# Norms of one or two token tiles in one-column steps, one tile scaled by VectorE, and two more banks for eight turned tiles

## The chip, the core and the metric

The kernel runs on one core of a Trainium2 chip. The metric is the device time of the program in microseconds (us), the median of several runs. The engines' names are those of the profile: PE is TensorE (matmuls and transposes; PEld is its weight load), DVE is VectorE, ACT is ScalarE, POOL is GpSimd, SP is SyncE, which issues most of the DMAs. TensorE's clock has two levels, 2.4 and 1.2 GHz; the profile gives the granted one as PEclk, 1.0 and 0.5.

## What is computed

Two transformer-like blocks run one after the other on 512 tokens of width 1024. The change lies at the place where the mixer's output joins the stream and the first feed-forward begins, and in norms of the same kind elsewhere. Of the reference this much matters:

```python
def _standardize(x):
    mu = mean(x); var = mean((x - mu) ** 2)          # over the 1024 features of a token
    return (x - mu) * rsqrt(var + LN_EPS)

def first_block(...):
    ...
    x = _layer_norm(ALPHA * x + (1.0 + g1) * mix, ln1_gain, ln1_bias)   # the outer norm
    h = _standardize(x) * (1.0 + sc2) + sh2                             # the inner norm
    f = _conv_glu_ffn(h, w_ffn_up, w_ffn_conv, b_ffn_conv, w_ffn_down)
    x = _layer_norm(ALPHA * x + (1.0 + g2) * f, ln2_gain, ln2_bias)
    return x

def second_block(x, mem, ...):
    ...                        # attention, convolution, cross attention to mem (256 tokens), MLP
    return rmsnorm(h, norm_final_g)
```

## The kernel before

The 512 tokens are four tiles of 128 (tiles 0 to 3), tokens on the partitions; `x_tok` holds them. The orders of work are written out by hand, one function for each engine (`tensor`, `scalar`, `vector`, `gpsimd`, `sync`); each engine runs its own list in order and waits on semaphores of the others.

**Weights.** Every weight block (128 x 1024) is read by a DMA of SyncE into one of three `raw` slots, rounded by ScalarE into `w_hi` (`high_to`, L1232, two halves of 128 x 512), and the rest `raw - w_hi` is made by GpSimd in `w_lo` (L2455, a two-tensor operation in SBUF, two halves). A product is three matmuls: high by high, high by low, low by high. A `raw` slot is read again only when GpSimd has made the low half of the block in it.

**The stretch of the change.** TensorE ends the mixer with a `tail` over eight banks: tiles 0 and 1 first, then tile 2, then tile 3. VectorE takes tiles 0, 1 and the pair (2, 3) in turn: `add_gated` joins them with the stream, `outer_norm` (tags m0, m1, m2) and `inner_norm` (m0n, m1n, m2n) follow. In a norm, `row_variance` aggregates the statistics (L1754) and writes var + eps (`variance`, L1765); ScalarE takes the root (`act_root`, L1237); `row_inverse` makes 1/root by a reciprocal (L1770) and a Newton step in three operations (L1771 to L1773, in `inverse`), for the inner norm also -mean/root (L1779). These small steps work on `sm`, one column per tile, as SCALAR_TENSOR_TENSOR operations with two tensors in SBUF, and each waits for the one before. L1792 and L1795 then apply an outer norm, with 512 columns.

The inner norm's result is applied by ScalarE: `norm_tiles` takes the root and calls `act_norm` (L1248), which writes x_tok scaled and shifted into `xn2` (in the profile it shows as `branch`, whose memory it shares). For the pair (2, 3) it writes tile 2, then tile 3. Between these, ScalarE's list holds the eight xk blocks: for each the copy of the product into `xkT` (L1536) and the split of a block three further on; the root of m2 stands behind the split made in the fourth of these rounds. TensorE computes these xk products (256 columns) while the norms are made.

**The turning.** When all four tiles of xn2 are there, TensorE turns them: `transpose` (L758) with key ("h2", f) makes, for each of 8 feature tiles f, four 128 x 128 transposes into one bank, taken from the ring `misc` of four banks, [2, 6, 3, 7]. ScalarE and VectorE modulate each turned tile in its bank and split it into `h_hi` (L1271) and `h_lo` (L1743, in `modulated_low`); h_lo frees the bank. Then `feature_pair` (L671 to L673) starts the feed-forward's blocks fg0 and fv0, in banks 0 and 1.

**Other norms of one or two tiles.** `row_inverse` also serves the norm of mem (two tiles), the outer norm after the feed-forward (f0, f1: two pairs) and the last norm (z0: tiles 0 and 1; z1: tile 2; z2: tile 3, in `last_root`). Norms over four tiles go through the same functions.

Of the kernel before, what the change touches and what calls it, by code (L numbers as in the profile page):

```python
# [155 lines left out]
def build(nc, io, out):  # L156
    with ExitStack() as ctx:
# [373 lines left out]
        root = signal("root_set", TAGS)  # L531
        scale_set = signal("scale_set", ["x", "mem", "m0n", "m1n", "m2n"])
        xn_set = signal("xn_set", ["x0", "x1", "x2", "x3", "m0", "m1", "m2", "m3"])
        x_scaled = signal("x_scale_set", 1)
# [256 lines left out]
        def tensor():  # L791
# [216 lines left out]
            ring["acc"], turn["acc"] = [0, 1, 2, 3], 3  # L1008
            ring["misc"], turn["misc"] = [2, 6, 3, 7], 3


            pe.wait_ge(*xn_set["m3"])
            for f in range(KD):
# [263 lines left out]
        def scalar():  # L1277
# [256 lines left out]
            for m in range(KD):  # L1534
# [4 lines left out]
                if m == 3:  # L1539
                    act_root("m2", 2, 2, 0)  # L1540
            norm_tiles("m2", xn2, 2, 2, False)

# [214 lines left out]
        def variance(tag, at_, n, row, eps, rms):  # L1757
            mean, var = mv[:, at_:at_ + n, 0], mv[:, at_:at_ + n, 1]
            v, t_ = sm[:, row, at_:at_ + n], sm[:, row + 2, at_:at_ + n]
            dve.settle()  # L1760
            if rms:
                ve.scalar_tensor_tensor(t_, mean, 1.0, mean, ALU.mult, ALU.mult).then_inc(*dve.step())
                dve.settle().scalar_tensor_tensor(v, t_, eps, var, ALU.add, ALU.add).then_inc(*var_set.up(tag))
            else:
                ve.scalar_tensor_tensor(v, var, eps, var, ALU.add, ALU.max).then_inc(*var_set.up(tag))  # L1765

        def inverse(tag, v, y, t_, done=None):
# [5 lines left out]
            dve.settle().scalar_tensor_tensor(y, t_, 1.5, y, ALU.add, ALU.mult).then_inc(*(done.up(tag) if done else dve.step()))  # L1773

        def row_inverse(tag, at_, n, row, shift=False):
            v, y, t_ = (sm[:, row + i, at_:at_ + n] for i in range(3))
            if shift:
                inverse(tag, v, y, t_)
                dve.settle().scalar_tensor_tensor(t_, mv[:, at_:at_ + n, 0], -1.0, y, ALU.mult, ALU.mult).then_inc(*scale_set.up(tag))  # L1779
            else:  # L1780
                inverse(tag, v, y, t_, scale_set if tag in scale_set.at else None)
# [118 lines left out]
        def vector():  # L1900
# [309 lines left out]
            for n, us in enumerate(((0,), (1,), (2, 3))):  # L2210
# [3 lines left out]
                outer_norm(f"m{n}", us[0], len(us), rows_m, rows1_in, mix_r)  # L2214
                inner_norm(f"m{n}n", us[0], len(us), LN_EPS, False)


# [427 lines left out]
```

## Time and profile before

| | |
|---|---|
| median of 3 runs | 1602.23 us (1602.12 to 1604.11) |
| the profiled execution, first to last instruction | 1604.7 us; no other time of it is recorded |
| TensorE (PE) | 1574.8 us busy, 98% of the span |
| weight loads (PEld) | 1289.5 us, 80% |
| VectorE (DVE) | 753.8 us, 47%, 1333 instructions |
| ScalarE (ACT) | 637.3 us, 40% |
| GpSimd (POOL) | 680.4 us, 42% |
| granted clock of TensorE, mean | 0.992 of full |

The shares are averages over many stages. With TensorE at 98%, time can be won where it waits, where its clock is low, and after its last matmul. The list of waits tells who released whom; the chain of waits follows the last instruction back; a timeline lists the instructions of one engine in order; the windows give the busy time of each engine and the granted clock in a stretch.

### The profile page before, as it was taken

Reading aid. Unit: us, or ns where it says so; the run is one execution under the profiler, and the core shown is the slowest. Engines: PE = TensorE matmul, PEld = TensorE weight load, DVE = VectorE, ACT = ScalarE, POOL = GpSimd, SP = SyncE. Lnnn points to the kernel's source line nnn. Section 1 sums busy time; section 2 is a strip of 40 time slices with the busy share of each in tenths; the row PEclk is TensorE's granted clock in tenths of the full one; section 3 lists DMA queues with packets and bytes.
Section 4 is the critical chain, followed back from the end, with each engine's and each line's share of the span. In section 5 each row is a group of like instructions: output and inputs, shape, how many; then the busy total and the mean of one; then the engine's idle time right before and its main releaser. Section 6 shows DMA issues by size and latency. Waiting matters only on the chain.

```text
span 1604.7 us, 19156 instructions
## 1 busy us (share of the span) xinstructions
PE 1574.8 (98%) x7560; PEld 1289.5 (80%) x7560; DVE 753.8 (47%) x1333; ACT 637.3 (40%) x1145; POOL 680.4 (42%) x518
## 2 busy tenths in 40 slices
PE   7999999999997999999999999999999999999998
PEld 5788867788896888888888887778878888888886
DVE  5999424646586352133308799752442421012203
ACT  3543563453434332233322335672452442224322
POOL 1584233244543544444455464004314444444442
PEclk8999999999999999999999999999999999999999
DMA  9576522278533353333333432002212332333332
GB/s 316 131 114 148 132 79 79 65 224 289 196 92 118 107 171 124 98 101 92 97 123 102 137 105 89 5 14 79 80 39 84 102 103 99 99 93 92 105 94 78
DMA packets 221706, 180.31 MB, mean 112 GB/s; under 512 B 24232, under 2 KB 184360, under 8 KB 221488
## 3 DMA queue, kind: packets, MB, share of 16 engines
q1 hardware_dynamic: 214512, 167.00, 35.8%
q10 hardware_dynamic: 7104, 12.08, 2.2%
q8 instruction: 60, 0.98, 0.2%
q14 instruction: 30, 0.25, 0.1%
HBM read 172.49 MB, written 6.55 MB: 112 GB/s over the span
## 4 chain that ended last, share of the span: by engine, by line
PE 76%; DVE 4%; ACT 2%; POOL 0%; issue 0%; DMA 0%; DVEq 0%; ACTq 0%
PE bank L631 13%; PE bank L632 13%; PE bank L637 13%; PE bank L714 9%; PE bank L713 9%; PE bank L718 9%; PE bank L758 2%; PE bank L1105 1%; PE bank L1076 1%; PE bank L741 1%; PE bank L742 1%; PE bank L743 1%; PE bank L1162 1%; PE bank L967 1%; PE bank L1148 0%; PE bank L1149 0%
## 5 line engine op out<-in xcount | busy, mean ns | idle before, releaser
L2455 POOL TENSOR_TENSOR w_lo<-raw,w_hi 128x512 fp32r<-128x512 f32 (+1 forms) x484 | 646.6, 1360 | 871.6 <-ACT w_hi L1232 871.0
L1232 ACT ACTIVATE w_hi<-raw 128x512 fp32r<-128x512 f32 (+1 forms) x484 | 276.2, 620 | 336.5 <-PE bank L718 255.9
L631 PE MATMUL bank<-h_hi,w_hi 128*128 128x512 f32 x936 | 367.2, 392 | 0.0
L632 PE MATMUL bank<-h_lo,w_hi 128*128 128x512 f32 x936 | 364.3, 389 | 0.0
L637 PE MATMUL bank<-h_hi,w_lo 128*128 128x512 f32 x936 | 250.3, 389 | 0.0
L631 PEld LDWEIGHTS bank<-h_hi,w_hi 128*128 128x128 f32 x936 | 175.7, 188 | 39.0 <-issue 2.4
L632 PEld LDWEIGHTS bank<-h_lo,w_hi 128*128 128x128 f32 x936 | 175.7, 188 | 36.6 <-issue 0.7
L637 PEld LDWEIGHTS bank<-h_hi,w_lo 128*128 128x128 f32 x936 | 175.7, 188 | 36.6
L2282 DVE SCALAR_TENSOR_TENSOR bank<-att_area,cols,bank 128x512 f32<-128x512 f32 x116 | 87.6, 755 | 3.9
L713 PE MATMUL bank<-w_hi,u_hi 128*128 128x512 f32 x224 | 87.1, 389 | 0.0
L714 PE MATMUL bank<-w_hi,u_lo 128*128 128x512 f32 x224 | 87.1, 389 | 0.0
L1815 DVE SCALAR_TENSOR_TENSOR x_tok<-bank,sm,x_tok 128x512 f32<-128x512 f32 x16 | 12.0, 749 | 150.3 <-PE bank L718 79.1
L2407 DVE TENSOR_TENSOR rel<-rel 128x512 f32<-128x512 f32 x32 | 23.1, 722 | 100.8 <-ACT rel L1720 100.8
L718 PE MATMUL bank<-w_lo,u_hi 128*128 128x512 f32 x224 | 68.9, 389 | 0.0
L1834 DVE TENSOR_TENSOR bank<-bank,grow 128x512 f32<-128x512 f32 x24 | 16.6, 691 | 99.9 <-PE bank L718 50.2
L713 PE MATMUL bank<-w_hi,h_hi 128*128 128x512 f32 x160 | 63.1, 395 | 0.0
L714 PE MATMUL bank<-w_hi,h_lo 128*128 128x512 f32 x160 | 62.3, 389 | 0.0
L713 PE MATMUL bank<-w_hi,act_hi 128*128 128x512 f32 x136 | 52.9, 389 | 0.0
L714 PE MATMUL bank<-w_hi,act_lo 128*128 128x512 f32 x136 | 52.9, 389 | 0.0
L2228 DVE TENSOR_SCALAR cv_t<-tmp_f,cols 128x512 f32<-128x512 f32 x22 | 12.0, 546 | 80.8 <-ACT tmp_f L1558 80.8
L718 PE MATMUL bank<-w_lo,h_hi 128*128 128x512 f32 x160 | 49.3, 389 | 0.0
L714 PEld LDWEIGHTS bank<-w_hi,u_lo 128*128 128x128 f32 x224 | 42.1, 188 | 8.7
(439 smaller groups left out, 2639.9 us busy)
## 6 DMA issues: line engine op xcount, KB each, us to landing
raw<-in_w_in SPq DMA_DIRECT2D x57, 512.0 KB, 4.2
raw<-in_w_ffn_up SPq DMA_DIRECT2D x44, 512.0 KB, 3.9
raw<-in_w_up SPq DMA_DIRECT2D x32, 512.0 KB, 4.0
raw<-in_w_down SPq DMA_DIRECT2D x32, 512.0 KB, 3.7
ada_ring<-in_w_ada SPq DMA_DIRECT2D x24, 512.0 KB, 5.8
raw<-in_w_ffn_down SPq DMA_DIRECT2D x20, 512.0 KB, 3.7
raw<-in_w_s_glu SPq DMA_DIRECT2D x16, 256.0 KB, 3.1
raw<-in_w_mlstm_down SPq DMA_DIRECT2D x8, 512.0 KB, 6.7
```

What stands on the lines that cost most here:

```text
L631: te.matmul(ps, wv[0][:, i, :], rh, start=(i == 0), stop=False)
L632: te.matmul(ps, wv[0][:, i, :], rl, start=False, stop=False)
L637: last = te.matmul(ps, wv[1][:, i, :], rh, start=False, stop=(i == kt - 1))
L713: te.matmul(bank[b][:, :], ah, wv[0][:, i, :], start=g == g_first and i == 0, stop=False)
L714: te.matmul(bank[b][:, :], al, wv[0][:, i, :], start=False, stop=False)
L718: last = te.matmul(bank[b][:, :], ah, wv[1][:, i, :], start=False, stop=g == g_last and i == gn - 1)
L758: last = te.transpose(ps[0:s_.shape[1], i * P:i * P + s_.shape[0]], s_, ident[0:s_.shape[0], 0:s_.shape[0]])
L1232: sc.activation(W_HI[SLOT[key]][:, part_], raw[:, RAW_SLOT[key], part_], ACT.Copy).then_inc(*hi_set.up((key, n_)))
L1834: ve.tensor_tensor(z, z, grow[:, s_], ALU.mult).then_inc(*dve.step())
L2282: dve.settle().scalar_tensor_tensor(acc, upad[:, f, j:j + S], w_, acc, ALU.mult, ALU.add).then_inc(*dve.step())
L2407: ve.tensor_tensor(sq, rl, rl, ALU.mult).then_inc(*u_sq.up(m))
L2455: gp_.tensor_tensor(W_LO[s_][:, part_], raw[:, RAW_SLOT[key], part_], W_HI[s_][:, part_].bitcast(F32), ALU.subtract).then_inc(*lo_made.up( ...
```

## The change

Three things change. First, where a norm covers one or two tiles, its small steps become one-tensor operations on one column each (TENSOR_SCALAR): the variance, the three Newton steps (new `column_inverse`, with the factors in another order) and the shift. The second tensor of the old operation becomes a scalar per partition, read from SBUF. Where there are two tiles there are two such operations in place of one; the two don't wait for each other. The reciprocal stays one operation on all columns. Second, tile 3 of xn2 is scaled by VectorE, right after it has made the scales of the pair; ScalarE scales tile 2 alone, and TensorE waits for both. Third, the ring of banks for the eight turned tiles gets banks 4 and 5 as well.

```diff
-        scale_set = signal("scale_set", ["x", "mem", "m0n", "m1n", "m2n"])
-        xn_set = signal("xn_set", ["x0", "x1", "x2", "x3", "m0", "m1", "m2", "m3"])
+        scale_set = signal("scale_set", ["x", "mem", "m0n", "m1n", "m2n", "m3"])
+        xn_set = signal("xn_set", ["x0", "x1", "x2", "x3", "m0", "m1", "m2"])
...
-            ring["misc"], turn["misc"] = [2, 6, 3, 7], 3
+            ring["misc"], turn["misc"] = [2, 6, 3, 7, 4, 5], 5
...
-            pe.wait_ge(*xn_set["m3"])
+            pe.wait_ge(*xn_set["m2"])
+            pe.wait_ge(*scale_set["m3"])
             for f in range(KD):
                 transpose(("h2", f), [xn2[:, t, f * P:(f + 1) * P] for t in range(TT)], h2_lo[f])
...
-            norm_tiles("m2", xn2, 2, 2, False)
+            act_root("m2n", 2, 2, 4)
+            act_norm("m2n", [x_tok[:, 2, :]], [xn2[:, 2, :]], 2, 4, False, ["m2"])
...
+            elif n <= 2:
+                for u in range(n):
+                    ve.tensor_scalar(v[:, u:u + 1], var[:, u:u + 1], eps, var[:, u:u + 1], ALU.add, ALU.max).then_inc(*(var_set.up(tag) if u == n - 1 else dve.step()))
             else:
                 ve.scalar_tensor_tensor(v, var, eps, var, ALU.add, ALU.max).then_inc(*var_set.up(tag))
...
+        def column_inverse(tag, v, y, t_, n, done=None):
+
+            cs = [slice(u, u + 1) for u in range(n)]
+            dve.wait_ge(*root[tag])
+            ve.reciprocal(y, y).then_inc(*dve.step())
+            dve.settle()
+            for c in cs:
+                ve.tensor_scalar(t_[:, c], v[:, c], y[:, c], -0.5, ALU.mult, ALU.mult).then_inc(*dve.step())
+            dve.settle()
+            for c in cs:
+                ve.tensor_scalar(t_[:, c], t_[:, c], y[:, c], 1.5, ALU.mult, ALU.add).then_inc(*dve.step())
+            dve.settle()
+            for c in cs:
+                ve.tensor_scalar(y[:, c], t_[:, c], y[:, c], None, ALU.mult).then_inc(*(done.up(tag) if done and c == cs[-1] else dve.step()))
+
         def row_inverse(tag, at_, n, row, shift=False):
             v, y, t_ = (sm[:, row + i, at_:at_ + n] for i in range(3))
-            if shift:
+            if n <= 2:
+                column_inverse(tag, v, y, t_, n, None if shift or tag not in scale_set.at else scale_set)
+                if shift:
+                    dve.settle()
+                    for u in range(n):
+                        ve.tensor_scalar(t_[:, u:u + 1], mv[:, at_ + u, 0:1], y[:, u:u + 1], -1.0, ALU.mult, ALU.mult).then_inc(*(scale_set.up(tag) if u == n - 1 else dve.step()))
+            elif shift:
                 inverse(tag, v, y, t_)
                 dve.settle().scalar_tensor_tensor(t_, mv[:, at_:at_ + n, 0], -1.0, y, ALU.mult, ALU.mult).then_inc(*scale_set.up(tag))
...
                 inner_norm(f"m{n}n", us[0], len(us), LN_EPS, False)
+            dve.wait_ge(*scale_set["m2n"])
+            ve.tensor_scalar(xn2[:, 3, :], x_tok[:, 3, :], sm[:, 5, 3:4], sm[:, 6, 3:4], ALU.mult, ALU.add).then_inc(*scale_set.up("m3"))
```

What moves, by the engines' lists (line numbers behind the change are those of the changed file). VectorE, outer norm of tiles 2 and 3, from the variance to the first wide operation, before (`mv` holds mean and variance, `sm` the norms' columns):

```order
L1765 SCALAR_TENSOR_TENSOR sm<-mv 128x2 [waits dve_step]
L1770 RECIPROCAL sm<-sm 128x2 [waits root_set]
L1771 SCALAR_TENSOR_TENSOR sm<-sm 128x2 [waits dve_step]
L1772 SCALAR_TENSOR_TENSOR sm<-sm 128x2 [waits dve_step]
L1773 SCALAR_TENSOR_TENSOR sm<-sm 128x2 [waits dve_step]
L1792 SCALAR_TENSOR_TENSOR bank<-bank,mv,rows_m 128x512 [waits dve_step]
```

The same place behind the change:

```order
L1768 TENSOR_SCALAR sm<-mv 128x1 [waits dve_step]
L1768 TENSOR_SCALAR sm<-mv 128x1
L1784 RECIPROCAL sm<-sm 128x2 [waits root_set]
L1787 TENSOR_SCALAR sm<-sm 128x1 [waits dve_step]
L1787 TENSOR_SCALAR sm<-sm 128x1
L1790 TENSOR_SCALAR sm<-sm 128x1 [waits dve_step]
L1790 TENSOR_SCALAR sm<-sm 128x1
L1793 TENSOR_SCALAR sm<-sm 128x1 [waits dve_step]
L1793 TENSOR_SCALAR sm<-sm 128x1
L1818 SCALAR_TENSOR_TENSOR bank<-bank,mv,rows_m 128x512 [waits dve_step]
```

Four steps have become eight, in four stages; only the first of a stage waits. At the end of the inner norm of the same tiles, ahead of the first turned tile's modulation, VectorE's list read:

```order
L1772 SCALAR_TENSOR_TENSOR sm<-sm 128x2 [waits dve_step]
L1773 SCALAR_TENSOR_TENSOR sm<-sm 128x2 [waits dve_step]
L1779 SCALAR_TENSOR_TENSOR sm<-mv,sm 128x2 [waits dve_step]
L1860 TENSOR_SCALAR bank<-bank,mod 128x512 [waits turned,mod_set]
L1743 SCALAR_TENSOR_TENSOR h_lo<-bank,h_hi 128x512 [waits h_hi_set] x2
```

and now:

```order
L1793 TENSOR_SCALAR sm<-sm 128x1 [waits dve_step]
L1793 TENSOR_SCALAR sm<-sm 128x1
L1802 TENSOR_SCALAR sm<-mv,sm 128x1 [waits dve_step]
L1802 TENSOR_SCALAR sm<-mv,sm 128x1
L2243 TENSOR_SCALAR branch<-x_tok,sm 128x1024 [waits scale_set]
L1886 TENSOR_SCALAR bank<-bank,mod 128x512 [waits turned,mod_set]
```

The operation on 1024 columns (tile 3 of xn2) is new on VectorE; ScalarE's list has one ACTIVATE of this size less. TensorE's turning of the eight feature tiles, four transposes in a row, before:

```order
L758 MATMUL bank2<-ident_57,branch_76 128x128 x4
L758 MATMUL bank6<-ident_57,branch_76 128x128 x4
L758 MATMUL bank3<-ident_57,branch_76 128x128 x4
L758 MATMUL bank7<-ident_57,branch_76 128x128 x4
L758 MATMUL bank2<-ident_57,branch_76 128x128 x4
L758 MATMUL bank6<-ident_57,branch_76 128x128 x4
L758 MATMUL bank3<-ident_57,branch_76 128x128 x4
L758 MATMUL bank7<-ident_57,branch_76 128x128 x4
```

and now:

```order
L758 MATMUL bank2<-ident_57,branch_76 128x128 x4
L758 MATMUL bank6<-ident_57,branch_76 128x128 x4
L758 MATMUL bank3<-ident_57,branch_76 128x128 x4
L758 MATMUL bank7<-ident_57,branch_76 128x128 x4
L758 MATMUL bank4<-ident_57,branch_76 128x128 x4
L758 MATMUL bank5<-ident_57,branch_76 128x128 x4
L758 MATMUL bank2<-ident_57,branch_76 128x128 x4
L758 MATMUL bank6<-ident_57,branch_76 128x128 x4
```

The first reuse of a bank is the seventh tile's instead of the fifth's. Banks 4 and 5 were last used by xk blocks, which ScalarE has copied by then.

## Rows read from the trace of the kernel before

**Rows 1.** the list of TensorE's waits: us in total, times, longest us

```profile
PE bank L758 <- ACT branch L1248: 8.3, 1, 8.3
```

**Rows 2.** timeline of TensorE, 483 to 520 us: start, us, line, count [idle before]

```profile
494.05 4.97 PE L758 MATMUL bank<-ident,branch 128*128 128x128 f32 x24 [8.30 <-ACT branch L1248]
499.68 1.43 PE L758 MATMUL bank<-ident,branch 128*128 128x128 f32 x8 [0.66 <-DVE h_lo L1743]
```

**Rows 3.** the chain of waits, 440 to 512 us: start, us, what

```profile
473.01 4.15 DMA raw<-in_w_xk
477.18 1.16 ACT w_hi L1232 x2
...
481.86 2.75 DVE bank L1792 x4
...
490.21 0.17 DVE sm L1765
...
491.63 2.38 ACT branch L1248 x2
```

**Rows 4.** timeline of VectorE, steps of the norms of tiles 0 to 3

```profile
448.53 1.28 DVE L1773 SCALAR_TENSOR_TENSOR sm<-sm 128x1 f32<-128x1 f32 x1
...
461.11 1.30 DVE L1773 SCALAR_TENSOR_TENSOR sm<-sm 128x1 f32<-128x1 f32 x1
...
476.88 1.12 DVE L1765 SCALAR_TENSOR_TENSOR sm<-mv 128x2 f32<-128x2 f32 x1
...
478.66 0.61 DVE L1771 SCALAR_TENSOR_TENSOR sm<-sm 128x2 f32<-128x2 f32 x1
479.30 1.23 DVE L1772 SCALAR_TENSOR_TENSOR sm<-sm 128x2 f32<-128x2 f32 x1
480.56 1.26 DVE L1773 SCALAR_TENSOR_TENSOR sm<-sm 128x2 f32<-128x2 f32 x1
```

**Rows 5.** timeline of GpSimd beside them

```profile
461.10 2.54 POOL L2455 TENSOR_TENSOR w_lo<-raw,w_hi 128x512 fp32r<-128x512 f32 x2 [10.05 <-ACT w_hi L1232]
470.42 12.64 POOL L2455 TENSOR_TENSOR w_lo<-raw,w_hi 128x512 fp32r<-128x512 f32 x10 [6.78 <-ACT w_hi L1232]
483.38 5.17 POOL L2455 TENSOR_TENSOR w_lo<-raw,w_hi 128x512 fp32r<-128x512 f32 x4 [0.32 <-ACT w_hi L1232]
```

**Rows 6.** timeline of VectorE, later one-tensor steps of one and four elements

```profile
998.74 0.15 DVE L2329 TENSOR_SCALAR sm<-sm 128x1 f32<-128x1 f32 x1
...
1138.09 1.23 DVE L2369 TENSOR_SCALAR sm<-sm 128x4 f32<-128x4 f32 x1
```

**Rows 7.** timeline of GpSimd at those two times

```profile
997.84 2.51 POOL L2455 TENSOR_TENSOR w_lo<-raw,w_hi 128x512 fp32r<-128x512 f32 x2 [2.40 <-ACT w_hi L1232]
...
1136.75 3.81 POOL L2455 TENSOR_TENSOR w_lo<-raw,w_hi 128x512 fp32r<-128x512 f32 x3 [12.81 <-ACT w_hi L1232]
```

**Rows 8.** VectorE by form: count | busy us, mean ns | idle before

```profile
L2377 DVE TENSOR_SCALAR sm<-sm 128x1 f32<-128x1 f32 x16 | 3.4, 215 | 0.6
...
L1852 DVE TENSOR_SCALAR grow<-xcT,sm 128x1024 f32<-128x1024 f32 x1 | 0.8, 753 | 0.0
```

**Rows 9.** timeline of ScalarE, its last copy of xkT

```profile
486.40 0.36 ACT L1536 ACTIVATE xkT<-bank 128x256 f32<-128x256 f32 x1
```

**Rows 10.** timeline of VectorE, low parts of turned tiles 0 to 3

```profile
496.86 1.45 DVE L1743 SCALAR_TENSOR_TENSOR h_lo<-bank,h_hi 128x512 fp32r<-128x512 f32 x2
...
498.94 1.45 DVE L1743 SCALAR_TENSOR_TENSOR h_lo<-bank,h_hi 128x512 fp32r<-128x512 f32 x2
```

**Rows 11.** windows: us, busy us of the engines, PEclk, DMA share, GB/s

```profile
490.00:490.50 0.50, 0.00 (x0) 0.00 (x0) 0.34 (x3) 0.10 (x1) 0.00 (x0) 0.81 0.74 217
...
497.00:497.50 0.50, 0.50 (x4) 0.26 (x2) 0.50 (x1) 0.50 (x2) 0.00 (x0) 0.86 0.00 0
```

**Rows 12.** timeline of VectorE at the end, the last add

```profile
1597.96 0.74 DVE L1815 SCALAR_TENSOR_TENSOR x_tok<-bank,sm,x_tok 128x512 f32<-128x512 f32 x1
```

**Rows 13.** timeline of TensorE, its last matmul

```profile
1597.32 0.39 PE L743 MATMUL bank<-tail_u,u_lo 128*128 128x512 f32 x1
```

## The prediction

> **What bounds the kernel now.** I read the list of TensorE's waits first. TensorE is busy for nearly the whole span, so a change gains only where TensorE stands still, or after its last matmul. The one long wait is 8.3 us ahead of the turning of xn2 (L758), put down to ScalarE's scaling [rows 1]. TensorE's timeline places it: idle from 485.75 to 494.05, then 24 transposes, a second wait of 0.66 us for VectorE's low parts, then the last 8, done at 501.11 [rows 2]. The chain of waits through that stretch shows who is late: VectorE with the outer norm of tiles 2 and 3 (from L1792 at 481.86), the inner norm's variance at 490.21, ScalarE's two tiles from 491.63 [rows 3].
>
> VectorE's timeline then shows steps that are far too long. On 1 or 2 elements per partition a step takes 0.17 us (L1765 in [rows 3]); L1773 of tiles 0 and 1 takes 1.28 and 1.30, and the steps of tiles 2 and 3 take 1.12, 0.61, 1.23 and 1.26 [rows 4]. GpSimd splits weights meanwhile: ten operations in 12.64 us from 470.42, so they end every 1.264 us, at 479.27, 480.53 and 481.80; the long steps end at 479.27, 480.53 and 481.82 [rows 4, 5]. L1773 at 461.11 starts with a GpSimd operation and ends with it. A two-tensor step in SBUF thus waits out a running GpSimd operation.
>
> **The change, part by part.** All sums are against the profiled span, 1604.7 us; the median of the runs is 1602.23, 2.5 us lower, and I take the difference to the median.
>
> *Does a one-element step escape?* The step at 998.74 (one tensor, one element) took 0.15 us inside a GpSimd operation that ran from 997.84 [rows 6, 7]. The one-tensor step of four elements at 1138.09 took 1.23 while GpSimd worked [rows 6, 7]. So it is by the single column that a step escapes. The Trainium skill ("Vector Engine (DVE) Microarchitecture Reference", section 5.1) lets a one-tensor step use both read ports when its count is even, or odd and alike in source and destination; by the second condition one column would wait too. Row 998.74 speaks against that; the sum by that rule is the slower rival below.
>
> *What a column step costs.* With a scalar read from SBUF it takes 0.215 us (L2377) [rows 8], 0.05 more than the old step. Two columns of one stage don't wait for each other. No row shows such a pair: the second costs between 0.06 (only its scalar's load) and a whole step of 0.25 (0.21 and the gap of 0.04). I take half, 0.13: a stage of two columns takes 0.38 where the old one took 0.20.
>
> *Tiles 0 and 1.* The two long steps shrink to 0.21: 1.07 and 1.09 less. The other steps (three in each outer norm, five in each inner norm, 16 in all) cost 0.05 each, 0.80 more. Tile 1 is ready 1.36 us earlier.
>
> *Tiles 2 and 3, outer norm.* Its root on ScalarE stands in the queue behind the split of a weight block that came by DMA (4.15 us from 473.01, then 1.16 on ScalarE from 477.18) [rows 3]. That chain starts from ScalarE's scaling of tile 1, so it moves by 1.36 and ends at 476.98. The variance would be there at 475.52 + 0.38 = 475.9: what is late next is this split, about 1.1 us, and VectorE waits for ScalarE. The first step starts at 478.66 - 1.36 = 477.30; three stages of 0.38 end at 478.44, where L1792 started at 481.86: **3.42 earlier**.
>
> *Inner norm.* GpSimd is done by then (four operations, 5.17 us from 483.38, to 488.55 before [rows 5], 1.36 earlier now), so nothing was stalled here and the columns only cost: 0.18 for the variance, 0.54 for three stages, 0.18 for the shift, 0.90 together. Its root waits for no copy: ScalarE's last xkT copy ended at 486.76 before [rows 9], and the root would come at 490.21 + 0.17 - 3.42 + 0.18 = 487.1. ScalarE starts at 491.63 - 3.42 + 0.90 = 489.11.
>
> *Tile 3 on VectorE.* ScalarE scales one tile, half of 2.38 [rows 3], and ends at 490.30. VectorE's tile takes 0.75 (L1852, as wide) [rows 8] and 0.06 for the second scalar; it lies beside ScalarE's and would cost 0.81 without that cover. Transposes start at 490.34, **3.71 us earlier**; TensorE's wait is 4.6 instead of 8.3.
>
> *Six banks.* Before, the last two turned tiles reused the banks of tiles 2 and 3 and waited for the low parts that end at 500.39; now they reuse those of tiles 0 and 1, which end at 498.31 [rows 10]. In place of 7.06 us from the first transpose to the last it is 4.98, **2.08 less**. The clock bounds this from both sides. Before, it fell from 2.4 to 1.2 GHz at about 490.3, in the wait, and rose at about 497.1, 3 us after work resumed [rows 11]; at 1.2 GHz a transpose takes 0.207 us (4.97/24) [rows 2]. All 32 at that level need 6.6 us, 1.6 more; at 2.4 GHz the first two turned tiles, which VectorE waits for, come 0.83 sooner. The new wait still reaches 490.3, so I take the low level for the first 3 us, which the 4.98 contains.
>
> The feature blocks behind this have no waits before, and their weights have: the next block's split follows ScalarE's turning work, which moves as far as the transposes. So the gain stands to the end of TensorE's work.
>
> *The end.* The last add started at 1597.96, after TensorE's last matmul at 1597.71 [rows 12, 13]: VectorE, not TensorE, sets the end, and GpSimd has no work left. The final norms have 1 or 2 columns: three stages at 0.18 for the pair, six steps at 0.05 for the others, **0.84 more**.
>
> *At nothing:* the memory norm (TensorE shows no wait there), and the norms of the second half (f0, f1): their stalls go too, but TensorE computes xv meanwhile and shows no wait for them. If that cover were gone, f0 alone would cost about 0.7 (four stages of two columns).
>
> Sum: -3.71 - 2.08 + 0.84 = **-4.95**; 1604.7 becomes 1599.75, and the median 1602.23 becomes **1597.3**.
>
> **The rivals.**
> 1. *Faster than that.* The clock stays at 2.4 GHz (0.83) and the weight block lands sooner, so the root doesn't wait (up to 1.1), with cheap second columns (eight pairs on the path and three at the end at 0.07, 0.77): -4.95 - 2.70 = -7.65, 1594.6; half of these give 1595.9. For it: the wait is shorter than before. Against: it still spans the moment at which the clock fell.
> 2. *Less.* The clock stays low for all transposes (+1.6) and second columns cost a whole step (+1.3): -2.05, 1600.2.
> 3. *Slower.* A column step waits for GpSimd as the old one did. Then tiles 0 and 1 keep their stalls and pay 14 scalar loads, 0.7; in the outer norm of tiles 2 and 3 eight steps wait for eight ends instead of four, 4 x 1.264 = 5.06 (GpSimd is busy to 488.55); 0.90 in the inner norm and 0.84 at the end; less 1.19 and 2.08: +4.2, 1606.5. It decides if a one-column step with its scalar in SBUF shows over 1 us beside GpSimd. For it: row 1138.09, and no row has a scalar from SBUF on one column beside GpSimd. Against: row 998.74.
> 4. *The stretch gains and the gain is lost later*, in waits for weights: +0.84, 1603.1. Against: no waits in the feature blocks.
> 5. *The whole wait goes*: transposes at 485.8: -8.3 - 2.08 + 0.84, 1592.7. Against: the sum above leaves 4.6 of it.
>
> **How the numbers follow.** Forecast 0.55 (1597.3, with 1595.9 to 1599.0 as its own range), rival 1 0.17, rival 2 0.15, rival 3 0.05, rival 4 0.05, rival 5 0.03. A change of 0.2% is 3.2 us, about what a measurement of this kernel can tell from none: faster means below 1599.0. Nearly all of the forecast, rivals 1 and 5 and a little of rival 2 lie there: 0.76. Most of rival 2, and rival 4: 0.19. Rival 3: 0.05. The range takes in the bounds of the clock and of the second column: 1594.5 to 1600.6.
>
> **What would show it.** Every one-column step near 0.21 us whatever GpSimd does; no step over 0.4 us in the norms of tiles 0 to 3; L1792's successor about 3.4 us earlier; the root of tiles 2 and 3 right behind a weight split; TensorE's wait near 4.6 us; transposes without the wait of 0.66, done some 5.8 us earlier; the stretch after the last matmul about 0.8 us longer. Wrong if column steps stretch over 1 us, if the wait stays above 7 us, or if TensorE shows new waits in the feature blocks.

## The result, and the profile after

Seven executions of the changed kernel took 1599.61 us in the median (1598.78 to 1600.9), seven of the kernel before beside them 1605.11 (1602.12 to 1606.09). The ratio is **0.9973, 95% interval 0.9962 to 0.9983**: about 4.3 us faster. Beside a later group of kernels it was 0.9975 (0.9965 to 0.9986). Eighty-seven executions of the kernel before, taken beside the experiments, have a median of 1604.4 us: the 1602.23 from which the prediction counted was 2 us low.

The profiled execution of the change spans 1598.5 us, 6.2 less than that of before, but 2.25 of this lies ahead of everything that the change touches. The first changed steps are those of the memory norm, and the reciprocal ahead of them stands at 404.50 where it stood at 406.75; from there to VectorE's second add of tile 0, behind its 8.65 us wait for TensorE, it is 38.33 us in both (442.83 and 445.08). Below, stretches are counted from that add, in VectorE's timelines of before and after:

```profile
445.08 0.70 DVE L1834 TENSOR_TENSOR bank<-bank,grow 128x512 f32<-128x512 f32 x1 [8.65 <-PE bank L743]
```

```profile
442.83 0.70 DVE L1860 TENSOR_TENSOR bank<-bank,grow 128x512 f32<-128x512 f32 x1 [8.65 <-PE bank L743]
```

TensorE's list of waits (first line), and its timeline from the end of the xk blocks, answer to [rows 1, 2]:

```profile
PE bank L758 <- ACT branch L1249: 4.5, 1, 4.5
```

```profile
488.00 6.33 PE L758 MATMUL bank<-ident,branch 128*128 128x128 f32 x32 [4.50 <-ACT branch L1249]
494.09 0.48 PE L671 MATMUL bank<-h_hi,w_hi 128*128 128x512 f32 x1
```

The wait is 4.5 us instead of 8.30, and the 32 transposes run through without a second wait; but they take 6.33 us, little less than the 7.06 of before. The first product of the feature pair (L671) starts 51.26 us after the second add of tile 0, where it stood at 55.78, by this line of the timeline of before:

```profile
500.86 0.48 PE L671 MATMUL bank<-h_hi,w_hi 128*128 128x512 f32 x1
```

VectorE's timeline answers to [rows 4], GpSimd's to [rows 5], ScalarE's to the middle of [rows 3]:

```profile
458.39 0.22 DVE L1793 TENSOR_SCALAR sm<-sm 128x1 f32<-128x1 f32 x1
...
473.35 0.33 DVE L1768 TENSOR_SCALAR sm<-mv 128x1 f32<-128x1 f32 x2
474.76 0.17 DVE L1784 RECIPROCAL sm<-sm 128x2 f32<-128x2 f32 x1 [1.08 <-ACT sm L1238]
474.96 0.34 DVE L1787 TENSOR_SCALAR sm<-sm 128x1 f32<-128x1 f32 x2
...
475.70 0.34 DVE L1793 TENSOR_SCALAR sm<-sm 128x1 f32<-128x1 f32 x2
476.07 2.73 DVE L1818 SCALAR_TENSOR_TENSOR bank<-bank,mv,rows_m 128x512 f32<-128x512 f32 x4
...
486.71 0.81 DVE L2243 TENSOR_SCALAR branch<-x_tok,sm 128x1024 f32<-128x1024 f32 x1
490.08 0.82 DVE L1886 TENSOR_SCALAR bank<-bank,mod 128x512 f32<-128x512 f32 x1 [2.56 <-PE bank L758]
```

```profile
458.26 2.54 POOL L2483 TENSOR_TENSOR w_lo<-raw,w_hi 128x512 fp32r<-128x512 f32 x2 [9.40 <-ACT w_hi L1233]
466.88 12.59 POOL L2483 TENSOR_TENSOR w_lo<-raw,w_hi 128x512 fp32r<-128x512 f32 x10 [6.09 <-ACT w_hi L1233]
```

```profile
473.48 1.16 ACT L1233 ACTIVATE w_hi<-raw 128x512 fp32r<-128x512 f32 x2 [1.08 <-DMA raw<-in_w_xk]
474.54 0.19 ACT L1238 ACTIVATE sm<-sm 128x2 f32<-128x2 f32 x1
```

The step at 458.39 takes 0.22 us although GpSimd's operation from 458.26 runs beside it; the one at its place took 1.30. Between 466.88 and 479.47 GpSimd works without a break, and the column steps of four stages from 473.35 to 475.70, two columns each, take 0.33 to 0.34 us a pair, 0.37 from one stage to the next. Their only wait is the 1.08 us ahead of the reciprocal, for the root that stands behind the split of a weight block on ScalarE: split at 473.48, root at 474.54.

TensorE's granted clock by windows (the number ahead of the last two) answers to [rows 11]:

```profile
486.50:487.00 0.50, 0.00 (x0) 0.00 (x0) 0.46 (x3) 0.29 (x1) 0.00 (x0) 0.58 0.89 245
488.00:490.00 2.00, 2.00 (x10) 2.00 (x11) 0.00 (x0) 0.75 (x1) 0.00 (x0) 0.50 0.07 21
493.00:493.50 0.50, 0.50 (x4) 0.50 (x3) 0.50 (x1) 0.49 (x1) 0.00 (x0) 0.59 0.00 0
493.50:494.00 0.50, 0.50 (x7) 0.50 (x6) 0.43 (x2) 0.50 (x2) 0.00 (x0) 1.00 0.00 0
```

The granted clock stood at 0.5, that is 1.2 GHz, from about 486.6 to 493.4. TensorE went idle at 483.50 and resumed at 488.00, so 5.4 us of the turning ran at the low level. In the kernel before the clock rose 3.1 us after TensorE resumed.

The end, timelines of TensorE and VectorE, answers to [rows 12, 13]:

```profile
1590.31 0.39 PE L743 MATMUL bank<-tail_u,u_lo 128*128 128x512 f32 x1
```

```profile
1591.61 0.75 DVE L1841 SCALAR_TENSOR_TENSOR x_tok<-bank,sm,x_tok 128x512 f32<-128x512 f32 x1
...
1594.45 0.21 DVE L1793 TENSOR_SCALAR sm<-sm 128x1 f32<-128x1 f32 x1
1594.70 1.41 DVE L2459 SCALAR_TENSOR_TENSOR x_tok<-x_tok,sm,grow 128x512 f32<-128x512 f32 x2
```

From the last matmul's end to the end of the span it is 7.80 us instead of 6.99.

### The profile page after: what moved, and what is told of

Same layout as the page of the kernel before. It is cut to its first block, busy times and chain, and to the rows that moved or that the text cites. A ratio compares the mean times of both kernels' runs of the same rounds, so it can differ in the third digit from the quotient of the medians.

```text
span 1598.5 us, 19178 instructions
## 1 busy us (share of the span) xinstructions
PE 1575.9 (99%) x7560; PEld 1290.8 (81%) x7560; DVE 756.5 (47%) x1357; ACT 636.2 (40%) x1144; POOL 681.6 (43%) x518
## 4 chain that ended last, share of the span: by engine, by line
PE 77%; DVE 4%; ACT 2%; POOL 0%; issue 0%; DMA 0%; DVEq 0%; ACTq 0%
PE bank L631 13%; PE bank L637 13%; PE bank L632 13%; PE bank L713 9%; PE bank L718 9%; PE bank L714 9%; PE bank L758 2%; PE bank L1106 1%; PE bank L1077 1%; PE bank L741 1%; PE bank L743 1%; PE bank L742 1%; PE bank L1163 1%; PE bank L967 1%; PE bank L1149 0%; PE bank L1150 0%
## 5 line engine op out<-in xcount | busy, mean ns | idle before, releaser
L718 PEld LDWEIGHTS bank<-w_lo,u_hi 128*128 128x128 f32 x224 | 42.0, 188 | 8.8
```

The costliest lines, as they stand in the source:

```text
L718: last = te.matmul(bank[b][:, :], ah, wv[1][:, i, :], start=False, stop=g == g_last and i == gn - 1)
```

## The experiments

All stretches, in us, each from one profiled execution. A is VectorE's second add of tile 0, T the first transpose, F the first product of the feature pair, L the last matmul. The last two columns give the median over all executions and the ratio to the executions of the kernel before that were taken beside it, with the 95% interval.

| kernel | A to T | T to F | F to L | L's end to end | median | ratio |
|---|---|---|---|---|---|---|
| before | 48.97 | 6.81 | 1096.46 | 6.99 | 1604.4 | 1 |
| change | 45.17 | 6.09 | 1096.22 | 7.80 | 1599.61 | 0.9973 (0.9962 to 0.9983) |
| change again (a9) | 45.37 | 6.33 | 1096.17 | 7.80 | 1601.1 | 0.9975 (0.9965 to 0.9986) |
| e1 steps only | 46.54 | 6.80 | 1099.37 | 7.81 | 1604.11 | 1.0004 (0.9995 to 1.0013) |
| e2 no steps | 47.77 | 5.28 | 1096.18 | 6.94 | 1602.08 | 0.9984 (0.9975 to 0.9993) |
| e3 four banks | 45.28 | 6.52 | 1099.40 | 7.82 | 1602.48 | 0.9999 (0.9989 to 1.0008) |
| e4 no split | 46.50 | 5.18 | 1096.18 | 7.75 | 1601.68 | 0.9986 (0.9977 to 0.9994) |
| e5 old end | 45.22 | 5.89 | 1096.14 | 6.92 | 1599.38 | 0.9966 (0.9954 to 0.9978) |
| e6 busy | 45.26 | 3.94 | 1096.18 | 7.83 | 1599.99 | 0.9972 (0.9959 to 0.9985) |
| e7 busy, four banks | 45.37 | 6.38 | 1100.36 | 7.76 | 1602.3 | 0.9987 (0.9977 to 0.9998) |
| e8 root first | 44.39 | 6.00 | 1096.20 | 7.76 | 1599.91 | 0.9965 (0.9952 to 0.9978) |
| e9 three edits | 44.38 | 3.95 | 1096.20 | 6.98 | 1596.36 | 0.9955 (0.9939 to 0.9971) |
| e10 three, filled | 44.39 | 3.95 | 1096.83 | 6.94 | 1597.47 | 0.9953 (0.9941 to 0.9965) |
| e11 steps, filled | 46.34 | 6.80 | 1096.87 | 7.78 | 1603.61 | 0.9989 (0.9981 to 0.9998) |
| e12 three, half filled | 44.39 | 3.94 | 1096.38 | 6.93 | 1596.9 | 0.9948 (0.9935 to 0.9961) |
| e13 before, half filled | 47.87 | 6.80 | 1096.47 | 6.94 | 1604.14 | 0.9992 (0.9984 to 1.0001) |
| e14 three again | 44.38 | 3.94 | 1096.19 | 6.95 | 1596.7 | 0.9952 (0.9938 to 0.9966) |

F to L is 1096.2 in most kernels and some 3 us more in e1, e3 and e7; that is a separate matter (e10 to e14 below).

### e1: the one-column steps alone

```diff
-            ring["misc"], turn["misc"] = [2, 6, 3, 7, 4, 5], 5
+            ring["misc"], turn["misc"] = [2, 6, 3, 7], 3
-            pe.wait_ge(*xn_set["m2"])
-            pe.wait_ge(*scale_set["m3"])
+            pe.wait_ge(*xn_set["m3"])
...
-            act_root("m2n", 2, 2, 4)
-            act_norm("m2n", [x_tok[:, 2, :]], [xn2[:, 2, :]], 2, 4, False, ["m2"])
+            norm_tiles("m2", xn2, 2, 2, False)
...
-            dve.wait_ge(*scale_set["m2n"])
-            ve.tensor_scalar(xn2[:, 3, :], x_tok[:, 3, :], ...
```

> The change with its one-column steps alone: ScalarE scales tiles 2 and 3 again and four banks take the turned tiles. Theory (the steps free the stalls, the tile on VectorE is worth half of ScalarE's 2.38 us, the banks little, because the transposes run at 1.2 GHz): TensorE's wait ahead of the turning is 5.7 us (4.50 of the change and 1.2), the first transpose to the last takes 6.3 to 7.1, and the last matmul's end to the end of the span 7.8. Net to the kernel before -1.0 to -2.0 us, ratio 0.9988 to 0.9994. Rival (the steps are worth little, tile and banks bring the gain): wait above 7 us, no change or slower by the 0.8 us at the end.

TensorE's timeline, the turning and the last attention head, and the windows at that head:

```profile
489.53 4.97 PE L758 MATMUL bank<-ident,branch 128*128 128x128 f32 x24 [5.86 <-ACT branch L1248]
495.15 1.42 PE L758 MATMUL bank<-ident,branch 128*128 128x128 f32 x8 [0.66 <-DVE h_lo L1743]
```

```profile
1071.58 4.93 PE L1105 MATMUL bank<-att_area 128*128 128x64 f32 x32 [0.94 <-ACT att_area L1635]
```

```profile
1073.00:1073.50 0.50, 0.50 (x7) 0.50 (x6) 0.00 (x0) 0.00 (x0) 0.50 (x2) 1.00 0.00 0
1074.00:1075.00 1.00, 1.00 (x6) 1.00 (x6) 0.00 (x0) 0.00 (x0) 0.51 (x1) 0.50 0.06 16
1081.00:1081.50 0.50, 0.50 (x4) 0.41 (x3) 0.00 (x0) 0.00 (x0) 0.00 (x0) 1.00 0.00 0
```

The stretch shows the theory's numbers: wait 5.86, first transpose to last 7.04, the end 7.81. T and F come 2.4 us earlier than in before. The times show no gain (1.0004, where 0.9988 to 0.9994 was expected). In the profile something else was lost: the clock fell a second time, at 1073.9, and F to L grew by 3 us. That the other executions lost their gain in the same way is not shown; six of the eleven had a mean clock of 0.990 or less.

### e2: tile and banks without the steps

```diff
 # on the kernel before
-            ring["misc"], turn["misc"] = [2, 6, 3, 7], 3
+            ring["misc"], turn["misc"] = [2, 6, 3, 7, 4, 5], 5
-            pe.wait_ge(*xn_set["m3"])
+            pe.wait_ge(*xn_set["m2"])
+            pe.wait_ge(*scale_set["m3"])
...
-            norm_tiles("m2", xn2, 2, 2, False)
+            act_root("m2n", 2, 2, 4)
+            act_norm("m2n", [x_tok[:, 2, :]], [xn2[:, 2, :]], 2, 4, False, ["m2"])
...
+            dve.wait_ge(*scale_set["m2n"])
+            ve.tensor_scalar(xn2[:, 3, :], x_tok[:, 3, :], ...
```

> The kernel before with tile 3 on VectorE and six banks, but the old two-tensor steps. Theory: the stalled steps beside GpSimd stay (two or more over 1 us among those of tiles 1 to 3), TensorE's wait falls by 1.2 alone, from 8.3 to 7.1, the turning takes 6.3 to 6.7 in place of 7.06, the stretch after the last matmul stays at 7.0: net -1.6 to -2.0 us, ratio 0.9988 to 0.9990. Rival (tile and banks bring the gain): -3 to -4 us, ratio near 0.9977.

VectorE's timeline, the steps of tiles 2 and 3, then TensorE's:

```profile
475.74 1.12 DVE L1767 SCALAR_TENSOR_TENSOR sm<-mv 128x2 f32<-128x2 f32 x1
...
477.41 0.71 DVE L1773 SCALAR_TENSOR_TENSOR sm<-sm 128x2 f32<-128x2 f32 x1
478.15 1.22 DVE L1774 SCALAR_TENSOR_TENSOR sm<-sm 128x2 f32<-128x2 f32 x1
479.40 1.22 DVE L1775 SCALAR_TENSOR_TENSOR sm<-sm 128x2 f32<-128x2 f32 x1
```

```profile
491.71 2.60 PE L758 MATMUL bank<-ident,branch 128*128 128x128 f32 x11 [7.09 <-ACT branch L1249]
```

All the long steps of [rows 4] are back. T comes 1.20 earlier, as one of ScalarE's two tiles should. The turning with six banks is 5.28 from T to F and 5.52 from first transpose to last, where 6.3 to 6.7 was expected and the whole change has 6.33; here the clock rose 3.8 us after work resumed.

### e3: four banks in the change

```diff
-            ring["misc"], turn["misc"] = [2, 6, 3, 7, 4, 5], 5
+            ring["misc"], turn["misc"] = [2, 6, 3, 7], 3
```

> The change with four banks for the turned tiles in place of six. Theory (at 1.2 GHz the transposes set the pace, not the banks): the last two turned tiles wait for the low parts of the third and fourth, which end 5.6 and 6.3 us after the first transpose; first transpose to last takes 6.7 to 7.1 in place of 6.33, so the banks are worth 0.4 to 0.8 us of time. Rival 1 (banks worth 2.08 as forecast, and the loss is elsewhere): 8.4. Rival 2 (worth nothing): 6.33.

TensorE's timeline, and the windows in which the clock fell and rose:

```profile
489.87 4.69 PE L758 MATMUL bank<-ident,branch 128*128 128x128 f32 x24 [4.61 <-ACT branch L1249]
495.22 1.42 PE L758 MATMUL bank<-ident,branch 128*128 128x128 f32 x8 [0.66 <-DVE h_lo L1745]
```

```profile
490.00:490.50 0.50, 0.50 (x5) 0.50 (x6) 0.00 (x0) 0.00 (x0) 0.00 (x0) 0.71 0.12 37
493.50:494.00 0.50, 0.50 (x5) 0.37 (x4) 0.50 (x2) 0.47 (x2) 0.00 (x0) 0.88 0.00 0
```

The wait of 0.66 us for the low parts is back; first to last is 6.77 us. T to F is 6.52 instead of 6.09 and 6.33, 0.2 to 0.4 us more. But the clock was not alike: here it was low from 490.2 to 493.6, for 3.4 us of the turning, in the change for 5.4. What the banks are worth at one clock follows under e7. The profile holds the second fall of the clock again, 3.2 us of the ratio's 4 us loss to the change; five of the eleven executions had a mean clock of 0.990 or less.

### e4: ScalarE scales both tiles

The edit is the part of e1 without its first two lines.

> The change with both tiles 2 and 3 scaled by ScalarE. Theory: the first transpose comes 1.2 us later (TensorE's wait 5.7 in place of 4.50), the rest as in the change, the turning near 6.0 to 6.4: +0.9 to +1.3 us to the change. Rival (the longer wait costs clock as well: the clock stays at 1.2 GHz as long after work resumes): turning 6.33 and +1.2 exactly. Rival (ScalarE's tile hidden): 4.5 and no difference.

The first transpose comes 1.33 us later (46.50), the feature pair only 0.42: the clock rose 3.6 us after work resumed instead of 5.4, so the turning was 0.9 shorter. The rival of a turning at 6.33 falls, and the expected +0.9 to +1.3 was too much for the trace. The ratios put e4 some 2 us behind the change, with intervals that overlap; one profile doesn't settle which is nearer.

### e5: the old steps in the last norms

```diff
-            if n <= 2:
+            if n <= 2 and tag[0] != "z":
                 column_inverse(...)
```

> The change with the old steps in the last norms alone (the pair of tiles 0 and 1, and tiles 2 and 3 one by one). Theory (GpSimd has no work left there, so the column steps only cost): the stretch from the last matmul's end to the end of the span is 7.0 us in place of 7.8, -0.8 us to the change. Rival (TensorE or the add and store of the last tile set the end): 7.8 as before, no difference.

The end is 6.92 us instead of 7.80: the column steps cost 0.88 there and save nothing.

### e6 and e7: TensorE kept at work in its wait, with six banks and with four

```diff
+            pe.wait_ge(*xk_out[4])
+            for _ in range(32):
+                te.matmul(bank[0][:, 0:NMEM], mn_hi[:, 0, 0:P], mn_hi[:, 0, :], start=True, stop=True)
             pe.wait_ge(*xn_set["m2"])
```

and, in e7 alone, the line of e3.

> The change with 32 products added on TensorE in its wait ahead of the turning: mn_hi by itself, 128x256, into bank 0, which is overwritten later; at 0.12 us each they take 3.84 of the 4.50 us. Nothing that is computed changes. Theory (the low clock ate the gain of the six banks): the granted clock stays near 1 through the turning, a transpose takes about 0.10 us, the first two turned tiles come 0.8 us sooner, first transpose to the first product of the feature pair takes 3.7 to 4.2 us in place of 6.1, -2.0 to -2.4 us to the change. Rival (VectorE's low parts, not the clock, set the pace): still 5 us or more, -1 us at most. Rival (the added work delays the start): first transpose later than 4.50 us after the last product of xk.

> The same 32 products added, with four banks for the turned tiles. Theory: at full clock the banks are what the last two turned tiles wait for, and their low parts end 4.8 and 5.5 us after the first transpose: the feature pair starts 5.9 us after the first transpose, so six banks are worth about 2 us at full clock (the 2.08 of the forecast) where they are worth 0.4 to 0.8 at the low clock. Rival (banks worth little at any clock): the feature pair starts as in the kernel with six banks and the added products, within 0.5 us.

TensorE's timeline and a window of the turning in e6, then the timeline of e7 and the window in which its clock fell:

```profile
484.81 4.00 PE L1014 MATMUL bank<-mn_hi 128*128 128x256 f32 x32
489.56 4.19 PE L758 MATMUL bank<-ident,branch 128*128 128x128 f32 x32 [0.74 <-ACT branch L1252]
493.50 0.47 PE L671 MATMUL bank<-h_hi,w_hi 128*128 128x512 f32 x1
```

```profile
491.00:492.00 1.00, 1.00 (x11) 1.00 (x10) 0.83 (x2) 0.97 (x3) 0.00 (x0) 1.00 0.00 0
```

```profile
488.11 1.97 PE L758 MATMUL bank<-ident,branch 128*128 128x128 f32 x16 [0.86 <-ACT branch L1252]
491.05 1.25 PE L758 MATMUL bank<-ident,branch 128*128 128x128 f32 x8 [0.97 <-DVE h_lo L1748]
492.96 1.88 PE L758 MATMUL bank<-ident,branch 128*128 128x128 f32 x8 [0.66 <-DVE h_lo L1748]
494.49 0.78 PE L671 MATMUL bank<-h_hi,w_hi 128*128 128x512 f32 x1
```

```profile
493.00:493.50 0.50, 0.50 (x3) 0.50 (x4) 0.50 (x1) 0.50 (x1) 0.00 (x0) 0.65 0.00 0
```

The clock stayed at its full level through the turning of e6, and T to F fell from the change's 6.09 to 3.94 us. The added products write nothing that the turning reads, so what differs there is the clock, and it cost 2.15. With four banks (e7) T to F is 6.38, 2.44 more. Not all of this is the banks: in e7 the clock fell at 493.2, so that the last eight transposes took 1.88 us where the eight ahead of them took 1.25. By estimate some 0.6 us of the 2.44 is that clock, and the banks are worth about 1.8 at the full level.

The other profiles give a series. With six banks, T to F is 5.18 and 5.28 where the clock rose 3.6 and 3.8 us after T (e4, e2), and 5.89, 6.00, 6.09 and 6.33 where it rose 5.0, 5.2, 5.4 and 5.9 us after T (e5, e8, the change, a9): half a microsecond for each further microsecond of low clock. With four banks and the rise 3.0 to 4.1 us after T it is 6.80 or 6.81 (before, e1, e11, e13) and 6.52 (e3). At like clocks, then, the banks are worth 1.2 to 1.6 us. With four banks the last turned tiles wait for low parts (0.97 and 0.66 us of wait in e7, 0.66 in e1 and e3); six banks bring what the clock lets them.

In times, e6 gains nothing that its interval can show (0.9972 beside 0.9973): two of its seven executions took 1603.4 and 1603.8 us, the other five 1597.3 to 1600.2. Its profile is 2.1 us shorter than that of the change from A on.

### e8: the root ahead of the weight split

```diff
+                if m == 3:
+                    act_root("m2", 2, 2, 0)
                 if m < KD - 1:
                     high_to(INDEX["xk", m] + 3)
-                if m == 3:
-                    act_root("m2", 2, 2, 0)
```

> The change with the root of tiles 2 and 3 put ahead of the weight split on ScalarE, where it stood behind it. Theory (the root waits for that split, which waits for its block): VectorE's wait ahead of the reciprocal falls from 1.08 to 0.3 us, the first transpose comes 0.7 us earlier, -0.7 us to the change if the later split (by 0.4 us) delays no product of xk. Rival (the split is what TensorE needs): a wait of TensorE in the xk blocks, and no gain.

ScalarE's and VectorE's timeline:

```profile
476.87 0.20 ACT L1238 ACTIVATE sm<-sm 128x2 f32<-128x2 f32 x1 [1.33 <-DVE sm L1768]
476.98 1.14 ACT L1233 ACTIVATE w_hi<-raw 128x512 fp32r<-128x512 f32 x2
```

```profile
477.11 0.17 DVE L1784 RECIPROCAL sm<-sm 128x2 f32<-128x2 f32 x1 [0.27 <-ACT sm L1238]
```

The wait ahead of the reciprocal is 0.27 us, T comes 0.78 earlier, and no new wait shows on TensorE. The 1.08 us that the forecast saw coming as "late next" was there to be had for an exchange of two lines.

### e9 and e14: the three edits together

e5, e8, and 26 products in place of 32 in the wait.

> The change with three edits at once: the old steps in the last norms, the root of tiles 2 and 3 ahead of the weight split, and 26 products added on TensorE in its wait (3.1 us, as the wait is 0.78 us shorter). Theory (the three shares are separate): second add of tile 0 to the first product of the feature pair 48.4 us (51.26 less 0.8 less 2.06), the last matmul's end to the end of the span 7.0: -3.6 us to the change, ratio to the kernel before 0.994 to 0.996. Rival (the clock falls elsewhere instead, or the shares overlap): less than -2 us.

> The three edits alone again, beside the two with half filling. Theory: some executions (2 of 6 the first time) with a mean clock of 0.990 and 5 us more than the rest, the others between 1595.5 and 1597; ratio 0.994 to 0.996. Rival (the two long executions were of that chip): none here.

A to F is 48.33 and 48.32 us, the end 6.98 and 6.95: the three shares add up. Medians of 1596.36 and 1596.7, ratios 0.9955 and 0.9952: this version beats both kernels, the change by some 3 us. Four of its twelve executions took 1601.1 to 1601.7 us with a mean clock of 0.990 or 0.991, the other eight 1595.4 to 1596.8 at 0.994 or 0.995.

### e10, e11, e12, e13: the waits at the last attention head filled

```diff
+            def fill(n):
+                for _ in range(n):
+                    te.matmul(bank[7][:, 0:64], kT[:, 0, 0:P], kT[:, 0, 0:64], start=True, stop=True)
             for h in range(H2):
+                if h + 1 == H2:
+                    fill(3)
                 pe.wait_ge(*at_p[h, TT - 1])
...
+                if h + 1 == H2:
+                    fill(8)
```

`fill` is called ahead of the two waits of the last head: 0.40 us ahead of the turning of its probabilities, 0.94 us ahead of its values. e10 is e9 with this, e11 is e1 with it; e12 is e9 and e13 the kernel before with fill(1) and fill(4).

> The same three edits, and TensorE's two waits at the last attention head (0.40 us ahead of the turning of its probabilities, 0.94 ahead of its values) filled with 3 and 8 products of kT by itself, 128x64, into bank 7, which is overwritten later; nothing that is computed changes. Theory (those waits let the clock fall in some executions, for 3.2 us of time): no execution with a low mean clock, feature pair to last matmul 1096.2 in every one, the spread of its times is smaller by some 3 us, median 0.3 to 1 us below the kernel with the three edits alone. Rival (the fall there doesn't come from these waits): the same share of low executions.

> The one-column steps alone (four banks, ScalarE scaling both tiles), with the same filled waits at the last attention head. 6 of 11 executions of the steps alone had a mean clock of 0.990 or less. Theory (those waits let the clock fall): none or one of these executions has, the median is 1.5 to 2.5 us below that of the steps alone (1604.11), near 1602, and the ratio to the kernel before 0.998 to 0.9995. Rival: again about half, and no gain.

> The three edits (old steps in the last norms, the earlier root, 26 products in TensorE's wait) with half the filling at the last attention head: 1 and 4 products in place of 3 and 8. In the traces each of those products is two passes of 0.107 us, so that 8 took 1.73 us in a wait of 0.94 and delayed the values by 0.6 us. Theory: 4 take 0.86 and fit, from the first product of the feature pair to the last matmul 1096.2 us in place of 1096.83, no execution with a mean clock of 0.990 or less, median 0.6 us below the kernel with the full filling: ratio near that of the three edits alone in their undisturbed executions, 0.994 to 0.9955. Rival (the fall at the last head needs no wait): low executions as without the filling (2 of 6).

> The kernel before with the half filling at the last attention head alone, 1 and 4 products. 12 of 70 executions of the kernel before had a mean clock of 0.988 or 0.989 and took 1606.2 to 1608.9 us. Theory (the clock falls at that head in them, for 3.2 us): no execution at 0.989 or less, none above 1606.2, median 0.3 to 1 us below the kernel before, ratio 0.9993 to 0.9998. Rival: the same share of low executions and the same spread.

TensorE's timeline of e10, whose first line is the eight products:

```profile
1066.65 1.90 PE L1084 MATMUL bank<-att_area 128*128 128x64 f32 x16
1068.38 3.74 PE L1117 MATMUL bank<-att_area 128*128 128x64 f32 x32
```

The eight products are sixteen records, 1.73 us from the first to the values behind them (1066.65 to 1068.38). The full filling costs 0.63 us from F to L, the half filling 0.18 in e12 and nothing in e13. The ten executions of e10 and e12 stay at a mean clock of 0.992 or more, where 4 of the 12 without filling were at 0.990 or 0.991. Of e11's twelve, two are at 0.990 (1603.8 and 1604.8 us) and none above that time, where six of e1's eleven were at 0.990 or less and five of these took 1605.4 to 1605.7. e13 has none of eleven at 0.989 or less, where 15 of the 87 of before were, at 1606.2 to 1608.9. All four counts point the same way, and none of the four profiles shows a fall there. So the second fall likely comes with those waits; the counts are small, the mean clock doesn't say where in an execution the clock was low, and a profile of the second fall exists for e1, e3 and e7 alone. It costs 3.2 us in e1 and e3, while the four long executions of e9 and e14 are some 5 us longer than the rest, so that part of their loss may lie elsewhere. In the medians the filling shows little. e11's is 1603.61, 0.5 us below e1's and not the 1.5 to 2.5 expected; e10's is 1.1 us above e9's where 0.3 to 1 below was expected; e12's is 0.2 above e14's; and e13's ratio holds no change. What makes the clock fall in one execution of a program and not in another, with the same 0.40 and 0.94 us of wait, these runs don't tell.

e13 shows one thing more. VectorE's timeline, steps of tiles 2 and 3 with the old steps:

```profile
474.84 1.13 DVE L1773 SCALAR_TENSOR_TENSOR sm<-mv 128x2 f32<-128x2 f32 x1
...
476.68 0.55 DVE L1779 SCALAR_TENSOR_TENSOR sm<-sm 128x2 f32<-128x2 f32 x1
477.26 1.22 DVE L1780 SCALAR_TENSOR_TENSOR sm<-sm 128x2 f32<-128x2 f32 x1
478.51 0.16 DVE L1781 SCALAR_TENSOR_TENSOR sm<-sm 128x2 f32<-128x2 f32 x1
```

Three long steps instead of the four of [rows 4]: the last of the stage, at 478.51, took 0.16 us and got in ahead of GpSimd's next operation. A to T is 47.87 instead of 48.97. So what the column steps save differs by about 1.1 us between these two executions with the old steps.

### a9: the change again

> The changed kernel again, unaltered, on the chip of the three kernels beside it, so that their medians can be held against it. Expected: from the second add of tile 0 (VectorE, behind its wait of 8.65 us) to the first product of the feature pair 51.2 to 51.9 us (the moment at which the clock rises differs between executions), from there to the last matmul 1096.2 us, or 1099.4 in an execution whose clock falls behind the last attention head. Ratio to the kernel before 0.996 to 0.998.

The clock rose 5.9 us after TensorE resumed; T to F is 6.33.

## Where the prediction was right, and the step that failed

The median of 1599.61 lies in the range, 2.3 us above the 1597.3 and just outside the forecast's own 1599.0. From A on, the trace lost 3.95 us (4.52 to F, 0.24 from F to L, less 0.81 at the end) where the forecast had 4.95. The term of the sum that failed is that of the six banks, 2.08 forecast and 0.73 measured, and in it the low clock, taken for the first 3 us of the turning and there for 5.4. Counted from the 1604.4 of the 87 executions the sum would have given 1599.5, next to the measured median; that nearness would have been luck, as the stretches show.

- **One-column steps escape GpSimd**: right. 0.21 to 0.22 us beside its operations, a pair 0.33 to 0.34. The slower rival is out. By the Trainium skill ("Vector Engine (DVE) Microarchitecture Reference", section 5.1) a one-tensor step may use both read ports when its count is odd and alike in source and destination. Here no one-column step took over 0.23 us, so for a count of one the measurement decides; whether such a step uses both ports these runs don't show. A second column was taken at 0.13 and costs 0.12 to 0.13.
- **Outer norm of tiles 2 and 3, 3.42 earlier**: 3.54, counted from A (476.07 less 2.25 ahead of it). The root behind the weight split, about 1.1 us of wait, came as said: 1.08. e8 shows the cause.
- **Transposes 3.71 earlier, wait 4.6**: 3.80 and 4.50. By parts, e1 has 2.43 for the steps where the sum has 2.52, and e2 1.20 for the tile where it has 1.19. The first of these holds against an execution of before with four long steps; against one with three it is 1.3.
- **Six banks, 2.08 less**: this is the step that failed. T to F shrank by 0.72, first to last by 0.73 (7.06 to 6.33, where 4.98 was forecast). I had carried the clock over from before: its fall at 490.3 and its rise 3 us after work resumes. But TensorE went idle 2.25 us earlier, and the clock fell 3.1 us after that where it had taken 4.6: low from 486.6 to 493.4 instead of 490.3 to 497.1, 6.8 us in both. The wait became shorter and the low stretch did not, so 5.4 us of it lay in the turning instead of 3.1 (5.9 in a9). Of the +1.6 that the rival "less" set for a clock that stays low, 1.35 came. e6 shows it: without the low clock T to F is 3.94. The wait for banks itself was sized nearly right. By the series under e7, a rise 3.1 us after T would have given T to F of about 5.0, an estimate, 1.8 below before.
- **The rival "less", second columns at a whole step**: didn't come; they cost half of that.
- **The end, +0.84**: 0.81, and e5 takes it away again.
- **No loss later**: right in the change (F to L 1096.22 against 1096.46). But the second fall of the clock, which I had not looked for, took 3.2 us in the profiles of e1 and e3, and executions of one kernel differ by 1.6 to 7.1 us, among them those of before from which I counted.

## What to carry to other kernels

A wait of TensorE has two prices, its length and the low clock behind it; a change that shortens the wait gains the first and may pay more of the second, and products in the wait that nothing reads took the second away (32 of them, 2.06 us from A to F); the first stayed. A small step by one-tensor operations on one column pays only where GpSimd works beside it: in the last norms it cost 0.88 us. Where a change moves the time by less than executions differ, count stretches between fixed points of the traces, and look at the mean clock of each execution before medians are compared.

## What was not expected of the hardware

- The rise of the clock after work resumed lay 3.0 us (e11), 3.1 (before), 3.5 (e13), 3.6 (e4), 3.8 (e2 and e3), 4.1 (e1), 5.0 (e5), 5.2 (e8), 5.4 (change) and 5.9 us (a9) behind the first transpose, in programs that differ little there. With six banks the four waits below 5 us had the late rises (5.0 to 5.9), those of 5.82 and 7.09 us the early ones (3.6 and 3.8). But e3, with a wait of 4.61 us, rose after 3.8: its clock fell 4.9 us after TensorE went idle, already in the turning, and was low for 3.4 us. In e11 it fell 5.3 us after, still in the wait, and was low for 3.4 us too. In the other nine it fell 2.1 to 4.6 us after and was low for 6.8. The Trainium skill ("TensorE: Matmul & The Clock Gate", Part 1, "What's actually happening") says that the monitor runs free and isn't started by the kernel, so that the moment of a change depends on where in it work begins. These numbers fit that and don't prove it.
- In e7 the clock fell at 493.2, in the turning, behind waits of 0.86, 0.97 and 0.66 us; in e1, e3 and e7 it fell a second time at 1073 to 1074, 2 to 3 us after a wait of 0.94 had ended, with TensorE at work.
- The start differs as well: A lies between 441.84 and 446.04 us, and in the seven of the seventeen profiles whose clock is at its full level from 40 to 60 us (the change, e1, e4, e5, e7, e9, e14) it lies at 442.99 or before, in the other ten at 443.03 or later.
